# Retention heads but the last: all four squares added on VectorE, and the one sum over partitions placed inside the next dense tile

### What is the reference?

```python
def retention_output(o, g, w_o):
    bsz, nh, L, dv = o.shape
    o = o * lax.rsqrt(jnp.mean(o * o, axis=-1, keepdims=True) + EPS)
    o = o.transpose(0, 2, 1, 3).reshape(bsz, L, nh * dv).astype(g.dtype)
    return (jax.nn.silu(g) * o) @ w_o
```

### Which lines change?

In the first three heads VectorE makes three additions in place of two, so `std` holds the sum of all four squares. The two matmuls with ones behind the last output tile are gone there; one matmul with ones stands in the next head's first query tile, behind the fourth of its eight weight tiles. The last head keeps its form, with counts of the semaphore adapted.

```diff
@@ head_pe, the query tiles of the next head
                     for k in range(KT):
                         wh, wl = wtile(b, k)
                         ins = three(dst[:], [(wh, wl, hx_hi[:, k, :], hx_lo[:, k, :])], k == 0, k == KT - 1)
+                        if n == 0 and k == 3:
+                            pe.wait_ge(ro_sum, per_head(i, 3, 0))
+                            nc.tensor.matmul(bn[:], ones[:], std[:], start=True, stop=True).then_inc(rsum_mm, 1)
@@ sum_pe, the last head's sum
-                    pe.wait_ge(ro_sum, per_head(i, 2, 2))
+                    pe.wait_ge(ro_sum, per_head(i, 3, 2))
                     nc.tensor.matmul(bn[:], ones[:], std[:], start=True, stop=False)
                     pe.wait_ge(x_free, before(jx + o_at + 4, i, 10))
                     nc.tensor.matmul(bn[:], ones[:], rsq[1][:], start=False, stop=True).then_inc(rsum_mm, 1)
@@ head_pe, behind the output tiles
                     gate_pe(1, take_x(pe, jx + plan[1], i, 10), (range(4), range(4, KT)), sum_pe)
                     for n in (2, 3):
                         gate_pe(n, take_x(pe, jx + plan[n], i, 10))
-                else:
-                    sum_pe(None)
@@ head_act
                     if e == 3:
-                        act.wait_ge(ro_sum, per_head(i, 2, 1))
+                        act.wait_ge(ro_sum, per_head(i, 3, 1))
                     nc.scalar.activation((std if e == 0 else rsq[e % 2])[:], src[:], ACT.Square).then_inc(x_free, 1)
@@ head_dve
-                for e in (1, 2):
+                for e in (1, 2) if last else (1, 2, 3):
                     dve.wait_ge(x_free, before(jx + o_at + 1 + e, i, 10))
-                    if e == 2:
-                        dve.wait_ge(ro_sum, per_head(i, 2, 1))
+                    if e >= 2:
+                        dve.wait_ge(ro_sum, per_head(i, 3, e - 1))
                     nc.vector.tensor_tensor(std[:], std[:], rsq[e % 2][:], ALU.add).then_inc(ro_sum, 1)
```

### What does the profiler show before the change?

One profiled execution on the slowest core, in us unless ns is written; L12 is line 12 of the kernel. 1 busy time (PEld: TensorE's weight loads), 2 busy tenths in 40 slices (PEclk: granted clock), 3 DMA queues, 4 the chain that ended last, 5 costly groups with the idle time before them and its releaser, 6 DMA issues.

```text
span 2313.3 us, 30339 instructions
## 1 busy us (share of the span) xinstructions
PE 2265.6 (98%) x10844; PEld 1883.5 (81%) x10844; DVE 1403.2 (61%) x2139; ACT 826.0 (36%) x1169; POOL 175.5 (8%) x104
## 2 busy tenths in 40 slices
PE   8999999999999999999999999999999999999998
PEld 3878878788888888888888878888888888888887
DVE  4557766679999866754646477565436446333322
ACT  4533442255554333313233243222223324322222
POOL 1000000026765000000000000000000000000000
PEclk9999999999999999999999999999999999999999
DMA  7441215423233725232332325666432332332322
GB/s 297 150 144 62 67 51 165 153 65 108 91 107 113 234 77 164 70 128 82 117 109 81 109 83 189 192 194 191 142 95 79 100 96 69 109 100 91 100 92 72
DMA packets 74344, 273.92 MB, mean 118 GB/s; under 512 B 8208, under 2 KB 9360, under 8 KB 73360
## 3 DMA queue, kind: packets, MB, share of 16 engines
q1 hardware_dynamic: 54816, 199.74, 27.0%
q10 hardware_dynamic: 19440, 72.96, 9.9%
HBM read 270.57 MB, written 2.10 MB: 118 GB/s over the span
## 4 chain that ended last, share of the span: by engine, by line
PE 90%; DVE 5%; ACT 2%; issue 1%; DMA 1%; SPq 0%; DVEq 0%; ACTq 0%
PE bank L447 86%; PE bank L1139 1%; DVE hx_lo L629 1%; DVE rstd L617 1%; DMA res<-in_x 1%; ACT hx_hi L567 1%; DVE tnorm L623 1%; PE bank L1027 0%; DVE hc_lo L683 0%; DVE rstd L2137 0%; DVE w_lo L406 0%; PE bank L1221 0%; PE bank L1163 0%; PE bank L1341 0%; DVE rt L2268 0%
## 5 line engine op out<-in xcount | busy, mean ns | idle before, releaser
L447 PE MATMUL bank<-hx_hi,w_hi 128*128 128x512 f32 (+1 forms) x1912 | 732.8, 383 | 15.9 <-DVE hx_lo L629 13.1
L447 PE MATMUL bank<-hx_lo,w_hi 128*128 128x512 f32 (+1 forms) x1912 | 721.4, 377 | 0.0
L447 PE MATMUL bank<-hx_hi,w_lo 128*128 128x512 f32 (+1 forms) x1912 | 721.4, 377 | 0.0
L406 DVE TENSOR_TENSOR w_lo<-w_raw,w_hi 128x1024 fp32r<-128x1024 f32 x304 | 372.5, 1226 | 416.9 <-ACT w_hi L398 410.2
L398 ACT ACTIVATE w_hi<-w_raw 128x1024 fp32r<-128x1024 f32 x350 | 369.0, 1054 | 391.0 <-PE bank L447 329.9
L447 PEld LDWEIGHTS bank<-hx_hi,w_hi 128*128 128x128 f32 x1912 | 362.7, 190 | 87.5 <-DVE hx_lo L629 12.7
L447 PEld LDWEIGHTS bank<-hx_hi,w_lo 128*128 128x128 f32 x1912 | 362.5, 190 | 65.6
L447 PEld LDWEIGHTS bank<-hx_lo,w_hi 128*128 128x128 f32 x1912 | 362.9, 190 | 64.8 <-issue 1.4
L2197 DVE SCALAR_TENSOR_TENSOR bank<-zpad,cols,bank 128x512 f32<-128x512 f32 x352 | 232.1, 741 | 4.6 <-ACT bank L1703 4.6
L447 PE MATMUL bank<-hid_hi,w_hi 128*128 128x512 f32 (+1 forms) x572 | 214.4, 375 | 0.0
L447 PE MATMUL bank<-hid_hi,w_lo 128*128 128x512 f32 (+1 forms) x572 | 213.3, 373 | 0.0
(11 more groups left out here) (315 smaller groups left out, 2783.3 us busy)
## 6 DMA issues: line engine op xcount, KB each, us to landing
w_raw<-in_wstream SPq DMA_DIRECT2D x350, 512.0 KB, 3.6
ada_raw<-in_ada_nk ACTq DMA_DIRECT2D x128, 512.0 KB, 4.0
ada_w<-in_ada_kn SPq DMA_DIRECT2D x5, 1024.0 KB, 13.8
dec<-in_dec ACTq DMA_DIRECT2D x4, 960.0 KB, 4.7
ada_w<-in_ada_kn SPq DMA_DIRECT2D x6, 512.0 KB, 7.4
res<-in_x SPq DMA_DIRECT2D x2, 768.0 KB, 16.1
crow<-in_crow SPq DMA_DIRECT2D x3, 512.0 KB, 8.6
out_x<-out_tok SPq DMA_DIRECT2D x3, 448.0 KB, 3.4
```

Of the source, the lines that this page charges most:

```text
L406: nc.vector.tensor_tensor(w_lo[nb.at % RING][:], w_raw[nb.at % RAW][:], w_hi[nb.at % RING][:].bitcast(F32), ALU.subtract).then_inc(lo_read ...
L447: ins = nc.tensor.matmul(out_ap, s, m, start=first and at == 0, stop=last and at == n - 1)
```

### What were the times without the change?

| what | value |
|---|---|
| time, median of 3 runs | 2314.6 us (2313.08 to 2315.29) |
| the profiled execution's own time | 2315.15 us |
| its span in the trace | 2313.3 us |
| TensorE (PE) busy | 2265.6 us, 98% of the span |
| TensorE weight loads (PEld) busy | 1883.5 us, 81% |
| VectorE (DVE) busy | 1403.2 us, 61% |
| ScalarE (ACT) busy | 826.0 us, 36% |
| granted TensorE clock | 0.995 of full speed |
| chain that ended last | PE 90%, DVE 5%, ACT 2%, issue 1%, DMA 1% |

### Did it help?

Change in run time: -0.21%.

The changed kernel takes 2309.47 us (median of 15 runs, 2308.47 to 2310.36); the kernel before, run beside it, 2314.61 us. The ratio is 0.9979 with a 95% interval of 0.9972 to 0.9986: faster by 5.1 us, 0.21%. The profiled execution itself took 2309.83 us, its span is 2308.0 us, and the granted clock is 0.995 of full speed as before. In a later timing one execution of the kernel before took 3011.73 us at a granted clock of 0.706; it stands outside every comparison.

What follows compares the result with a forecast made beforehand. The prediction took TensorE to bound the kernel where the change acts. About 1.45 us saved at each of three boundaries made 4.3 us, so 2314.6 - 4.3 = 2310.3 us, with a range of 2308.8 to 2312.2 us.

Steps and rivals of the forecast that it cites:

- two matmuls and a wait at a boundary cost 2.30 us: Between heads: of 2.76 us between dense matmuls, two matmuls with ones and their wait take about 2.30 us of TensorE's time.
- one matmul inside the tile 0.85 us: In the next head's dense tile: the one remaining matmul with ones takes 0.85 us, read from the last head, no visible wait.
- the gain is 1.45 us a head and 4.3 us in all: At three boundaries between heads: about 1.45 us saved at each, 4.3 us together, all on the path setting the end.
- TensorE would not wait for the third addition: In the next head's tile: VectorE's added 0.69 us leaves the sum complete at about 1.9 us, needed after 2.7 us.
- root and reciprocal come about 0.3 us later: Behind the sum: both start about 0.3 us later by the clock, about 1.7 us later against TensorE's work.
- the lag is absorbed: On VectorE, before the product with w_o: 2.28 us of idle time some 26 us after the reciprocal should absorb its lag.
- the 3 us a head that a late VectorE might have cost: Next head: TensorE waits for late VectorE, say 3 us a head, about 2319 us; slower by over 0.2% had chance 0.04.
- the 4.3 us are the whole of it: Whole kernel: 2314.6 less the boundaries' 4.3 us gives 2310.3 us, with no other gain counted.
- a gain just under 0.2%: Whole kernel: 4.3 us is 0.19%, under the 4.6 us bound; chances 0.60 within 0.2%, 0.36 faster by over 0.2%.

### Why was the prediction right, and what the median has beyond its sum?

The main cause: at three boundaries between heads TensorE spends 0.86 us on the sum over partitions where it spent 2.30 us on two matmuls and a wait, and TensorE bounds the kernel. In the trace the stretch of the heads, from the first head's last dense matmul to the last head's sum, shrank from 379.88 to 375.66 us, 4.22 us; with TensorE's time at the boundaries padded back to 2.30 us the kernel took 2314.44 us, against 2314.77 us for the kernel before.

- That two matmuls and a wait at a boundary cost 2.30 us, and one matmul inside the tile 0.85 us, so that the gain is 1.45 us a head and 4.3 us in all: right within 0.1 us (1.40 us a head). The two parts were also shown alone. Putting both matmuls inside the tile without the third addition shortened the head stretch by 1.67 us; leaving the one matmul out of the changed kernel's three heads shortened that kernel's stretch by another 2.52 us, so it costs its full length. The Trainium skill, page "FP8 and Floating Point Precision", section "TensorE Precision Notes", counts four passes through the array for true fp32; the trace, with 0.86 us against 0.23 us for an fp32r matmul of the same shape, 3.7 times as long, agrees.
- That TensorE would not wait for the third addition, complete at 1.9 us and needed at 2.7 us: right. In the first head it ended 2.0 us behind the first query matmul's start (961.26 against 959.25), and TensorE came to the sum at 961.97.
- That root and reciprocal come about 0.3 us later and the lag is absorbed: right. The sum came 1.3 us later against the end of the head, but the table load ahead of the root had hidden most of that already, and the root waited 0.24 us. VectorE's idle time ahead of the key split fell from 2.28 to 1.50 us, and TensorE's only wait in the heads stayed at 0.8 us in three; the 3 us a head that a late VectorE might have cost did not come.
- That the 4.3 us are the whole of it, giving 2310.3 us and, as the likeliest case, a gain just under 0.2%: right for the heads (4.22 us), and 2309.47 us lies within the stated range of 2308.8 to 2312.2 us, but the sum took the rest of the kernel as unchanged. The median gain was 5.1 us (0.21%), and in a second timing of the same kernel 5.5 us, so 0.9 and 1.2 us more than the heads gave. On which side of 0.2% the median fell was decided by this remainder and not by the mechanism. It is not clear of noise: the 95% intervals of the two timings, 3.2 to 6.5 us and 3.2 to 7.6 us, hold 4.2 us too. The remainder is no clock saved at the boundaries, as far as can be seen: in the profile of the kernel before the clock was full through all the heads, and filling the wait of that kernel with work left its median at 2314.64 us against 2314.77 us.

Which part of the kernel outside the heads holds the remainder stays open. The profiles show two things that vary there from execution to execution: when the first input arrives, and how many pieces of the chain run partly at the low clock. Busy time by stretches after the first normalization of the second feed-forward block, first of the kernel before, then of the kernel after (granted clock before the DMA share):

```profile
1394.00:1398.00 4.00, 4.00 (x23) 4.00 (x23) 3.86 (x10) 2.12 (x5) 0.00 (x0) 0.57 0.00 0
```

```profile
1390.00:1394.00 4.00, 3.92 (x32) 3.92 (x33) 3.82 (x10) 2.04 (x4) 0.00 (x0) 1.00 0.00 0
```

Before, TensorE came out of a wait of 1.97 us at half clock; after, out of one of 1.78 us at the same place at full clock. The length of the wait does not sort the two cases: behind a wait of 1.86 us there the clock was low in the second profile of the changed kernel (first line), and behind one of 1.98 us it was full in the profile of the kernel with only the place changed (second line):

```profile
1389.89:1393.89 4.00, 4.00 (x24) 4.00 (x25) 3.86 (x9) 2.04 (x4) 0.00 (x0) 0.70 0.00 0
1392.74:1396.74 4.00, 4.00 (x33) 4.00 (x34) 3.86 (x9) 2.04 (x4) 0.00 (x0) 1.00 0.00 0
```

What it costs is seen in the next piece of the chain that ended last, of the kernel before and after, the same 1614 matmuls:

```profile
1393.74 349.68 PE bank L447 x1614
1390.09 348.19 PE bank L447 x1614
```

That is 1.5 us. A piece of 291 matmuls near the start took 48.11 us before and 49.57 us after, with the low clock in the longer one, which makes up for it: outside the heads three long pieces ran partly at the low clock in either profile. Between these two profiles the rest of the span differs by 1.1 us (1933.4 against 1932.3 us), and 1.0 us of that is the arrival of the first input, at 24.37 us before and 23.39 us after, long ahead of the changed stretch. All eight profiles taken, those of the experiments included, fit this account. Less the arrival of the first input, the rest of the span is 1908.6 to 1909.1 us in the six with three such pieces, and 1907.3 to 1907.4 us in the two with two pieces.

For the timed executions the mean granted clock of each is on record. Over 26 executions of the kernel before it was 0.9955 on average (of values given to three decimals), over the changed kernel's two timings 0.9959 and 0.9963; with the old length of the boundaries put back it was 0.9953 (one sum, padded) and 0.9956 (old kernel, wait filled), against 0.9955 for the kernel before beside them. Within the kernel before, executions at 0.995 took 1.1 us longer on average than those at 0.996; at that rate the two differences come to 0.4 and 0.8 us, an estimate. So it is likely that the changed kernel met the low clock less often outside the heads, and that this is at least a part of the remainder. It is not shown: no run held the clock fixed, and the arrival of the input is known for the profiled executions only.

### What carries over to other kernels?

Where TensorE bounds the kernel, a small reduction between two dense stages is priced by TensorE's time from the last dense matmul to the next, waits included: here 2.30 us, of which 0.59 us was the wait. Move it far enough into the next dense tile that its operand is ready (2.0 us here, 2.7 us given), and fold on another engine what would take a second matmul. The addition needs the new place: at the old one it made the kernel 5.3 us slower. The new place with both matmuls took 1.67 us off the stretch of the heads. Check also what the result waits for behind it: because a table load ran meanwhile, a sum that came 1.3 us later held the root up by only 0.24 us.

### What did the runs show of the hardware that was not expected?

- With the third addition at the old place, TensorE waited 1.9 to 2.0 us between dense tiles; in the profiled execution the granted clock fell to the level of 1.2 GHz (0.51 to 0.54 of full speed) behind all three waits, at about 1.7 us each beyond the wait itself. The other executions of that kernel, with mean clocks of 0.993 to 0.996, say that it need not be all three each time. With waits of 0.3 us at the same places the clock did not fall.
- At one wait for a normalization the outcome varied and did not follow the length of the wait: low clock behind 1.97 and 1.86 us, full clock behind 1.78 and 1.98 us. A piece of the chain with such a stretch took about 1.5 us longer.
- Outside the heads the arrival of the first input and the number of pieces met by the low clock account for the length of that part in all eight profiles: with 1.5 us taken off for each such piece, they agree within 0.5 us.
